# One attention stage rearranged: four heads' transposes in one group, the later heads' scores one unit later, one more weight's low part on GpSimd

## The chip, the cores and the metric

The kernel runs on one core of a Trainium2 chip. The metric is device time in microseconds (us). The kernel before took 406.2 us (median of three runs, 405.85 to 406.28).

## The reference

The program is one layer of a hybrid network on 256 tokens of width 1024. A wide projection feeds three mixers (softmax attention of 8 heads, a Mamba-2 scan, an mLSTM); their outputs are concatenated, projected and added, and a gated feed-forward part follows. Everything is float32.

```python
h = rmsnorm(x, norm1_w[l])
proj = jnp.einsum('bsd,dp->bsp', h, w_in[l])
(aq, ak, av, z, xbc, dt_raw, m_qk, m_v, m_o, m_i, m_f) = split_columns(proj, PROJ_SIZES)
aq = rmsnorm(aq.reshape(head_shape), q_norm_w[l])
ak = rmsnorm(ak.reshape(head_shape), k_norm_w[l])
y_att = moba_attention(aq, ak, av.reshape(head_shape))
y_ssm = mamba2_ssd(z, xbc, dt_raw, ...)
y_mlstm = mlstm_chunkwise(m_qk, m_v, m_o, m_i, m_f, ...)
mix = jnp.concatenate([y_att, y_ssm, y_mlstm], axis=-1)
x = x + jnp.einsum('bsm,md->bsd', mix, w_out[l])
x = x + conv_glu(rmsnorm(x, norm2_w[l]), ...)
```

With 256 tokens and blocks of 256 keys, the attention is plain causal attention. For each head it computes, for 256 queries, the softmax over the keys at or before the query, times the values.

## The kernel before, in words

Each large product is made from two parts of each float32 operand: a high part, rounded to the format that TensorE reads fast, and a low part, the remainder. The weights are cut into units of 128 x 2048, numbered in the order of use: units 0 to 23 of the input projection, 24 to 31 of the output projection (`U_OUT` = 24), then the feed-forward part. For every unit SyncE loads it into one of three slots, ScalarE rounds it (`whi`, `split` at L456), and VectorE subtracts (`wlo`, `split` at L923). For a short list of units, `POOL_UNITS` at L63, GpSimd does the subtraction instead (L416). A slot is loaded again when the low part of its unit is there.

TensorE runs the units in order. The work of the three mixers lies between them: for each engine, tables (`at`, `first_at`) name the jobs that follow (or, on ScalarE and VectorE, come ahead of the split in) a unit's turn. In turn u ScalarE and VectorE run `first_at` jobs, then the split of unit u + 2, then the `at` jobs. Each engine runs its list in order, and semaphores hold an instruction until its data are there.

The change is in the turns 20 to 23, where the gate z of the scan is projected (units 20 to 23) while the attention is computed:

- `s_out(h)`: TensorE makes the scores of head h in PSUM. `p_mask(h)` (VectorE, L1143 to L1146): adds the causal mask, takes the maximum of the 128 keys and of the 256 keys, and scales the two maxima by a constant, a 128 x 2 instruction at L1146 that releases `p_masked`. `p_exp(h)` (ScalarE, L626): the exponential. `p_scale(h)` (VectorE, L1150 and L1153): divides by the sum.
- `pT_out(h)` (TensorE, L1566): three transposes of the probabilities into PSUM. `pT_copy(h)` (ScalarE, L633): copies them to SBUF. `o_out(h)` (TensorE): probabilities times values. The first `o_out` waits until all eight heads are masked, since it writes a PSUM bank that the scores of the last heads occupied.
- `att_hi`, `att_lo`: high and low part of the attention's output, which unit 24 reads first.
- `z_low`, `z_sum`: ScalarE and VectorE take z out of PSUM. `m_norm`, `m_ssq`, `m_gate`: the last steps of the mLSTM.

PSUM banks are shared: scores of heads 4 to 7 and the transposes of heads 0 to 3 use the same four banks one after the other, which is what the waits in `s_out` and `pT_out` guard.

Of the kernel before, what the change touches and what calls it, by code (L numbers as in the profile page):

```python
# [34 lines left out]

def build(nc, A, out):
    _, T, D = A["x"].shape
    NT = T // P
    KD = D // P
    AW, DH = D // 2, 64  # L40
    AH = AW // DH
# [11 lines left out]
    assert (T, D, SH, AH, MH) == (256, 1024, 16, 8, 4) and FC % 2 == 0 and FJ % 2 == 1  # L53

    GROUPS, _, _ = columns(D, SH)
    NCONV = 5
    G_MV, G_AQ, G_AK, G_MO, G_AV, G_Z = 5, 6, 7, 8, 9, 10
    U_Z = 2 * G_Z

    U_OUT = 2 * len(GROUPS)  # L60
    U_FFN = U_OUT + len(OUT_PAIRS)
    SPLIT = (512, 400)
    POOL_UNITS = (5, 6, 7, 8, 9, 10, 12, U_FFN + 1)  # L63
    NR = 3

    with ExitStack() as ctx:
# [3 lines left out]
        def sem(name):  # L70
            return ctx.enter_context(nc.semaphore(name))
# [101 lines left out]
        C_G, C_ENM, C_WI = (96, 100), (104, 108), 112  # L173

        _, p_n2, p_scw, p_scb, p_mcw, p_mcb, p_mn, p_sn = 0, 8, 16, 64, 76, 108, 116, 120
        p_fcw, p_fcb, p_qn = P, P + 3 * FC, P + 4 * FC
        p_b3 = p_qn + 2
# [16 lines left out]
        s = type("Signals", (), {name: sem(name) for name in names})  # L194
# [43 lines left out]
        def score_home(h):  # L238

            return pj[0][:, h * 512:h * 512 + 384] if h < 2 else bank[h % 2 if h < 4 else h - 4][:, 0:384]  # L240

        def turned_p(h):

            return bank[(2, 3, 0, 1)[h % 4]][:, 0:384]
# [42 lines left out]
        def lo_ready(eng, u):  # L287
# [3 lines left out]
            elif isinstance(u, int) and u == 1:  # L291
                eng.wait_ge(s.w1_lo, 4)
            elif isinstance(u, int) and u in POOL_UNITS:
                eng.wait_ge(s.lo_pool, POOL_UNITS.index(u) + 1)
            elif isinstance(u, int):
                eng.wait_ge(s.lo_done, u - 1 - sum(v < u for v in POOL_UNITS))
            else:
                eng.wait_ge(s.lo_done, u + (-1 - len(POOL_UNITS)))

# [85 lines left out]
        def _(pool):  # L385
# [36 lines left out]
            nc.gpsimd.tensor_tensor(turned_b[0:16, 2 * P:3 * P], r_dec[:, 0:P], r_u[:, 0, 0:P], ALU.mult).then_inc(s.rows_sc, 1)  # L422
            for u in POOL_UNITS:
                if 5 < u < 10:
                    split(u)


            for u in POOL_UNITS:
                if 10 <= u < 13:
# [18 lines left out]
        def _(act):  # L448
# [215 lines left out]
            def at(slot, job, *args):  # L664
                jobs.setdefault(slot, []).append((job, args))

            def first_at(slot, job, *args):
                first_jobs.setdefault(slot, []).append((job, args))
# [54 lines left out]
                at(19, p_exp, h)  # L723
            for h in (2, 3):
                at(20, p_exp, h)
            first_at(21, pT_copy, 0)
            first_at(21, pT_copy, 1)
            at(21, z_low, 0)
            at(21, m_norm, 1)
            first_at(22, z_low, 1)  # L730
            at(22, exp_table)
            at(22, pT_copy, 2)
            at(22, z_low, 2)
            at(22, pT_copy, 3)
            at(22, p_exp, 4)
            at(22, p_exp, 5)
            at(23, att_hi, 0)
# [159 lines left out]
        def _(dve):  # L897
# [315 lines left out]
            def at(slot, job, *args):  # L1213
                jobs.setdefault(slot, []).append((job, args))

            def first_at(slot, job, *args):
                first_jobs.setdefault(slot, []).append((job, args))
# [53 lines left out]
            at(21, z_sum, 0)  # L1271
            at(21, m_gate, 0)
            at(21, m_ssq, 1)
            first_at(22, p_mask, 4)
            first_at(22, p_mask, 5)
            first_at(22, z_sum, 1)
            at(22, m_gate, 1)
            at(22, z_sum, 2)
            at(22, p_mask, 6)
            at(22, p_mask, 7)  # L1280
            at(22, p_scale, 4)
            at(22, p_scale, 5)
            at(22, att_lo, 0)
# [215 lines left out]
        def _(pe):  # L1499
# [65 lines left out]
            def transpose(dst, src, k=P):  # L1565
                return nc.tensor.transpose(dst, src, ident[0:k, 0:k])  # L1566

            def mm(dst, a, b, start=True, stop=True):
                return nc.tensor.matmul(dst, a, b, start=start, stop=stop)  # L1569
# [176 lines left out]
            def s_out(h):  # L1746
                pe.wait_ge(s.qk_normed, 2)
                if h < 2:
                    pe.wait_ge(s.mo_ready, 1)
                elif h in (4, 5):  # L1750
                    pe.wait_ge(s.p_masked, h - 1)
                elif h >= 6:
                    pe.wait_ge(s.pT_copied, h - 5)
                hp = slice(64 * (h % 2), 64 * (h % 2) + 64)
                q, k = qkT[hp, h // 2, :], qkT[hp, 4 + h // 2, :]
                mm(score_home(h)[:, 0:P], q[:, 0:P], k[:, 0:P])
                mm(score_home(h)[:, P:384], q[:, P:T], k).then_inc(s.s_ps, 1)

            def pT_out(h):

                pe.wait_ge(s.p_scaled, 2 * h + 2)
                if h == 0:
                    pe.wait_ge(s.y_added, 4)
                elif h in (2, 3):
                    pe.wait_ge(s.p_masked, h + 3)
                elif h == 4:
                    pe.wait_ge(s.att_lo, 2)
                elif h >= 6:
                    pe.wait_ge(s.mlT_lo, 2 * h - 10)
                for i in range(3):  # L1770
                    ins = transpose(turned_p(h)[:, i * P:(i + 1) * P], pr[h][:, i * P:(i + 1) * P])
                ins.then_inc(s.pT_ps, 1)
# [32 lines left out]
            def at(slot, job, *args):  # L1805
                jobs.setdefault(slot, []).append((job, args))
# [19 lines left out]
            for h in range(4):  # L1826
                at(18, s_out, h)
            for h in range(4):
                at(20 + h // 2 * 2, pT_out, h)
                at(21, s_out, h + 4)  # L1830
                at(23, o_out, h)
                at(24, pT_out, h + 4)
            for h in range(4, AH):
# [237 lines left out]
```

## Time and profile before

| | |
|---|---|
| median of three runs | 406.2 us (405.85 to 406.28) |
| profiled execution, its own time | 405.96 us |
| its span in the trace | 403.8 us |
| TensorE (PE) busy | 399.2 us, 99% |
| VectorE (DVE) busy | 306.5 us, 76% |
| ScalarE (ACT) busy | 258.5 us, 64% |
| GpSimd (POOL) busy | 48.2 us, 12% |
| TensorE's granted clock | 1.00 of full speed |

The profile shows one execution. PE is the matmul side of TensorE. The idle time of an engine that does not set the end costs nothing. In the timelines a start and a duration are given for each instruction, or for a run of equal ones; successive instructions of one engine overlap a little in the record, so the pace is read from start to start. The times in the rows count from the start of the span.

### The profile page before, as it was taken

The page shows a single profiled execution, that of the slowest core. Times are in us where ns is not written, and L with a number is a line of the kernel's source. Part 1 is how long each engine was busy: PE and PEld are TensorE (multiplying, and loading weights), DVE is VectorE, ACT ScalarE, POOL GpSimd, SP SyncE. Part 2 cuts the span into 40 slices and gives each one's busy share as a digit, 9 for nine tenths or more (in the row PEclk, how much of TensorE's full clock was granted, in tenths as well). Part 3 has the DMA queues.
Part 4 walks back from the last instruction along what each step waited for, and adds up shares of the span by engine and source line. Part 5 has one row for each costly group of instructions (what it writes and reads, how often), then busy time and mean ns, then how long its engine had stood idle before and what let it go on. Part 6 is the DMA issues. An engine that isn't in the chain of part 4 may idle for free.

```text
span 403.8 us, 5997 instructions
## 1 busy us (share of the span) xinstructions
PE 399.2 (99%) x2247; PEld 344.5 (85%) x2247; DVE 306.5 (76%) x445; ACT 258.5 (64%) x359; POOL 48.2 (12%) x30
## 2 busy tenths in 40 slices
PE   8999999999999999999999999999999999999996
PEld 8998888888888888888888888888888888888885
DVE  3999887679585889979666678976777667776775
ACT  5979848785599866897536485556553565535540
POOL 3107964421011000000004000000000000000000
PEclk9999999999999999999999999999999999999999
DMA  8864763774554423246554355656535565355202
GB/s 295 314 264 153 261 265 123 297 226 152 212 189 134 181 104 117 99 173 238 186 182 154 111 203 209 208 209 208 183 136 207 201 208 208 127 210 187 100 0 104
DMA packets 12643, 74.08 MB, mean 183 GB/s; under 512 B 1336, under 2 KB 2768, under 8 KB 4432
## 3 DMA queue, kind: packets, MB, share of 16 engines
q1 hardware_dynamic: 12616, 73.81, 51.0%
q8 instruction: 13, 0.21, 0.2%
q14 instruction: 6, 0.05, 0.0%
q10 hardware_dynamic: 8, 0.00, 0.0%
HBM read 72.74 MB, written 1.07 MB: 183 GB/s over the span
## 4 chain that ended last, share of the span: by engine, by line
PE 98%; DMA 1%; DVE 1%; issue 0%; ACT 0%; DVEq 0%; ACTq 0%
PE pj L1544 27%; PE pj L1545 15%; PE pj L1503 8%; PE pj L1505 8%; PE pj L1504 8%; PE mx L1569 6%; PE mx L1504 6%; PE mx L1505 6%; PE mx L1503 6%; PE mx L1544 3%; PE mx L1566 2%; PE pj L1547 2%; PE mx L1545 1%; DMA x_pad<-in_x 1%; PE pj L1614 1%; PE pj L1620 0%
## 5 line engine op out<-in xcount | busy, mean ns | idle before, releaser
L1544 PE MATMUL pj<-hT,whi 128*128 128x512 f32 x468 | 163.5, 392 | 0.0
L923 DVE TENSOR_TENSOR wlo<-w_b,whi 128x2048 fp32r<-128x2048 f32 x55 | 125.9, 2290 | 47.7 <-ACT whi L456 47.7
L1545 PE MATMUL pj<-hT,wlo 128*128 128x256 f32 x496 | 139.1, 281 | 0.0
L456 ACT CAST whi<-w_b 128x2048 fp32r<-128x2048 f32 x63 | 120.3, 1909 | 26.9 <-PE pj L1505 21.3
L1544 PEld LDWEIGHTS pj<-hT,whi 128*128 128x128 f32 x468 | 87.6, 187 | 19.0
L1545 PEld LDWEIGHTS pj<-hT,wlo 128*128 128x128 f32 x496 | 93.6, 189 | 1.6 <-issue 0.5
L416 POOL TENSOR_TENSOR wlo<-w_b,whi 128x2048 fp32r<-128x2048 f32 x8 | 37.1, 4632 | 115.2 <-ACT whi L456 96.8
L839 ACT COPY st_b<-pj 128x512 f32<-128x512 f32 x22 | 12.9, 587 | 40.4 <-PE pj L1545 40.4
L1503 PE MATMUL pj<-whi,hT 128*128 128x512 f32 x96 | 38.1, 397 | 0.0
L1505 PE MATMUL pj<-whi,hT 128*128 128x512 f32 x96 | 37.4, 390 | 0.0
L1504 PE MATMUL pj<-wlo,hT 128*128 128x512 f32 x96 | 37.4, 390 | 0.0
L1505 PE MATMUL mx<-whi,mixT_lo 128*128 128x512 f32 x86 | 33.6, 391 | 0.0
L1504 PE MATMUL mx<-wlo,mixT_hi 128*128 128x512 f32 x86 | 33.6, 391 | 0.0
L1503 PE MATMUL mx<-whi,mixT_hi 128*128 128x512 f32 x86 | 33.5, 389 | 0.0
L868 ACT ACTIVATE cb_b<-acc 128x512 f32<-128x512 f32 x10 | 6.3, 634 | 28.1 <-DVE acc L1426 28.1
L1410 DVE TENSOR_TENSOR mqkT<-st_b,pj 128x512 f32<-128x512 f32 x22 | 15.0, 684 | 11.5 <-ACT st_b L839 11.5
L1011 DVE SCALAR_TENSOR_TENSOR acc<-pj,par,acc 128x255 f32<-128x255 f32 (+2 forms) x42 | 18.2, 477 | 4.4 <-ACT acc L502 3.9
L1503 PEld LDWEIGHTS pj<-whi,hT 128*128 128x128 f32 x96 | 18.1, 188 | 3.8 <-issue 0.3
L1505 PEld LDWEIGHTS pj<-whi,hT 128*128 128x128 f32 x96 | 18.0, 188 | 3.8
L1504 PEld LDWEIGHTS pj<-wlo,hT 128*128 128x128 f32 x96 | 18.0, 188 | 3.5
L1426 DVE SCALAR_TENSOR_TENSOR acc<-gr,par,acc 128x255 f32<-128x255 f32 (+1 forms) x40 | 17.5, 480 | 2.4 <-ACT acc L844 1.2
L1503 PEld LDWEIGHTS mx<-whi,mixT_hi 128*128 128x128 f32 x86 | 16.1, 188 | 3.5
(281 smaller groups left out, 593.0 us busy)
## 6 DMA issues: line engine op xcount, KB each, us to landing
w_b<-in_w_in SPq DMA_DIRECT2D x23, 1024.0 KB, 4.8
w_b<-in_w_up SPq DMA_DIRECT2D x22, 1024.0 KB, 4.7
w_b<-in_w_down SPq DMA_DIRECT2D x11, 1024.0 KB, 4.7
w_b<-in_w_out SPq DMA_DIRECT2D x8, 1024.0 KB, 4.8
seg_b<-ld_rows SPq DMA_DIRECT2D x4, 512.0 KB, 6.5
x_pad<-in_x SPq DMA_DIRECT2D x2, 512.0 KB, 3.7
w_b<-in_w0c SPq DMA_DIRECT2D x1, 512.0 KB, 6.5
Wm_b<-m_rows_d SPq DMA_DIRECT2D x1, 512.0 KB, 5.5
```

The costliest lines, as they stand in the source:

```text
L416: nc.gpsimd.tensor_tensor(wlo[:, u % NR, :], wraw[:, u % NR, :], whi[:, u % NR, :].bitcast(F32), ALU.subtract).then_inc(s.lo_pool, 1)
L456: nc.scalar.copy(whi[:, slot, :], wraw[:, slot, :]).then_inc(s.hi_done, 1)
L923: nc.vector.tensor_tensor(wlo[:, slot, :], wraw[:, slot, :], whi[:, slot, :].bitcast(F32), ALU.subtract).then_inc(s.lo_done, 1)
L1011: ins = nc.vector.scalar_tensor_tensor(out=acc[:, b, i, back:T], in0=conv_block(g, b, i)[:, 0:T - back], scalar=par[:, w:w + 1], in1=acc[: ...
L1410: nc.vector.tensor_tensor(gv[:, h, :, :], low[:, h, :, :], high(h, 0), ALU.add).then_inc(s.summed, 1)
L1426: ins = nc.vector.scalar_tensor_tensor(out=acc[:, 0, k, back:T], in0=gr[:, k, 0:T - back], scalar=par[:, bass.ds(i * 2 + (p_fcw + FC * (2 ...
L1503: pe_mm(ps, a_hi, b_hi, start=start, stop=False, skip_group_check=shared)
L1504: pe_mm(ps, a_hi, b_lo, start=False, stop=False, skip_group_check=shared)
L1505: return pe_mm(ps, a_lo, b_hi, start=False, stop=stop, skip_group_check=shared)
L1544: ins = nc.tensor.matmul(ps, whi[:, slot, w], hT[:, k, :, :], start=k == 0, stop=False, skip_group_check=True)
L1545: ins = nc.tensor.matmul(ps[:, 0:T], wlo[:, slot, w], hT[:, k, 0, :], start=early, stop=k == KD - 1, skip_group_check=True)
L1569: return nc.tensor.matmul(dst, a, b, start=start, stop=stop)
```

## The change

The edit moves instructions and waits; it computes the same values.

- TensorE: `pT_out(0)` to `pT_out(3)` follow unit 21 together (before: heads 0 and 1 after unit 20, heads 2 and 3 after unit 22). `s_out(4)` to `s_out(7)` follow unit 22 (before: unit 21). The waits that guard the banks are set anew.
- ScalarE: the four `pT_copy` stand together at the head of turn 22, ahead of the rounding of unit 24.
- VectorE: `p_mask(4)` to `p_mask(7)` stand together, behind `z_sum(1)` and `m_gate(1)`; the subtraction of unit 24 is no longer on this engine.
- GpSimd: the subtraction of unit 24 (`U_OUT`).

```diff
-    POOL_UNITS = (5, 6, 7, 8, 9, 10, 12, U_FFN + 1)
+    POOL_UNITS = (5, 6, 7, 8, 9, 10, 12, U_OUT, U_FFN + 1)
...
-            first_at(21, pT_copy, 0)
-            first_at(21, pT_copy, 1)
...
+            for h in range(4):
+                first_at(22, pT_copy, h)
             at(22, exp_table)
-            at(22, pT_copy, 2)
             at(22, z_low, 2)
-            at(22, pT_copy, 3)
...
-            first_at(22, p_mask, 4)
-            first_at(22, p_mask, 5)
             first_at(22, z_sum, 1)
-            at(22, m_gate, 1)
+            first_at(22, m_gate, 1)
+            for h in range(4, AH):
+                at(22, p_mask, h)
             at(22, z_sum, 2)
-            at(22, p_mask, 6)
-            at(22, p_mask, 7)
...
-                elif h in (4, 5):
-                    pe.wait_ge(s.p_masked, h - 1)
-                elif h >= 6:
-                    pe.wait_ge(s.pT_copied, h - 5)
+                elif h >= 4:
+                    pe.wait_ge(s.pT_copied, min(h - 1, 4))
...
-                elif h in (2, 3):
-                    pe.wait_ge(s.p_masked, h + 3)
...
-                at(20 + h // 2 * 2, pT_out, h)
-                at(21, s_out, h + 4)
+                at(21, pT_out, h)
+                at(22, s_out, h + 4)
```

In the pieces below a row is an instruction (or a run of equal ones) with its tiles and the semaphores it waits for; lines after the edit have numbers lower by two to four.

ScalarE before, from the end of turn 20 to the rounding of unit 24 (`L633` is `pT_copy`, `L615` is `z_low`, the `L456` rows round units 23 and 24):

```order
L633 COPY xdt_b<-mx1 128x384 [waits pT_ps] x2
L456 CAST whi<-w_b 128x2048 [waits unit_done,wdma2]
L615 COPY sz_b<-pj0 128x512 [waits unit_done]
L642 ACTIVATE acc<-Wm_b 128x512 [waits h_ready]
L645 ACT_TABLE_LOAD
L645 ACTIVATE stat<-stat 128x4 [waits mnorm_ssq]
L615 COPY sz_b<-pj1 128x512 [waits unit_done]
L456 CAST whi<-w_b 128x2048 [waits unit_done,wdma0]
```

The same stretch after the edit:

```order
L456 CAST whi<-w_b 128x2048 [waits unit_done,wdma2]
L615 COPY sz_b<-pj0 128x512 [waits unit_done]
L642 ACTIVATE acc<-Wm_b 128x512 [waits h_ready]
L645 ACT_TABLE_LOAD
L645 ACTIVATE stat<-stat 128x4 [waits mnorm_ssq]
L615 COPY sz_b<-pj1 128x512 [waits unit_done]
L633 COPY xdt_b<-mx1 128x384 [waits pT_ps] x2
L633 COPY xdt_b<-mx0 128x384 [waits pT_ps] x2
L456 CAST whi<-w_b 128x2048 [waits unit_done,wdma0]
```

Two copies left the place ahead of the rounding of unit 23, and four now stand ahead of that of unit 24.

VectorE before, from the first late mask to the subtraction of unit 24 (`L1143` to `L1146` are one `p_mask`, `L1164` is `z_sum`):

```order
L1143 TENSOR_TENSOR cb_b<-mx0,cmask 128x384 [waits pT_ps,s_ps]
L1144 TENSOR_REDUCE sums<-cb_b 128x1 [waits vec]
L1145 TENSOR_REDUCE sums<-cb_b 128x1
L1146 TENSOR_SCALAR sums<-sums 128x2 [waits vec]
L1164 TENSOR_TENSOR sz_b<-pj1,sz_b 128x512 [waits z_low]
L923 TENSOR_TENSOR wlo<-w_b,whi 128x2048 [waits hi_done]
L1115 RECIPROCAL stat<-stat 128x4 [waits mo_ready,mnorm_rt]
L1117 TENSOR_TENSOR Wm_b<-Wm_b,stat 128x4x128 [waits vec]
L1118 TENSOR_TENSOR Wm_b<-Wm_b,so_b 128x4x128 [waits vec]
L1164 TENSOR_TENSOR sz_b<-pj0,sz_b 128x512 [waits z_low]
L1143 TENSOR_TENSOR xw_b<-mx1,cmask 128x384 [waits pT_ps,s_ps]
```

The same engine after the edit, from `z_sum(1)` on (lines two lower):

```order
L1162 TENSOR_TENSOR sz_b<-pj1,sz_b 128x512 [waits z_low]
L1113 RECIPROCAL stat<-stat 128x4 [waits mo_ready,mnorm_rt]
L1115 TENSOR_TENSOR Wm_b<-Wm_b,stat 128x4x128 [waits vec]
L1116 TENSOR_TENSOR Wm_b<-Wm_b,so_b 128x4x128 [waits vec]
L1141 TENSOR_TENSOR seg_b<-mx0,cmask 128x384 [waits y_ps,s_ps]
L1142 TENSOR_REDUCE sums<-seg_b 128x1 [waits vec]
L1143 TENSOR_REDUCE sums<-seg_b 128x1
L1144 TENSOR_SCALAR sums<-sums 128x2 [waits vec]
L1141 TENSOR_TENSOR cb_b<-mx0,cmask 128x384 [waits pT_ps,s_ps]
```

The subtraction is gone from between the masks, and the four masks stand behind the mLSTM's gate in one run.

TensorE before, behind unit 21 (`xbcT` is the tile of queries and keys; the last row opens unit 22):

```order
L1569 MATMUL mx0<-xbcT 128x128 [waits p_masked,qk_normed]
L1569 MATMUL mx0<-xbcT 128x256
L1569 MATMUL mx1<-xbcT 128x128 [waits pT_copied,qk_normed]
L1569 MATMUL mx1<-xbcT 128x256
L1569 MATMUL mx1<-xbcT 128x128 [waits pT_copied,qk_normed]
L1569 MATMUL mx1<-xbcT 128x256
L1545 MATMUL pj0<-hT,wlo 128x256 [waits lo_done,z_sum]
```

The same place after the edit (`L1562` is a transpose):

```order
L1562 MATMUL mx1<-ident,cb_b 128x128 [waits y_added,p_scaled]
L1562 MATMUL mx1<-ident,cb_b 128x128 x2
L1562 MATMUL mx1<-ident,xw_b 128x128 [waits p_scaled]
L1562 MATMUL mx1<-ident,xw_b 128x128 x2
L1562 MATMUL mx0<-ident,sz_b 128x128 [waits p_scaled]
L1562 MATMUL mx0<-ident,sz_b 128x128 x2
L1562 MATMUL mx0<-ident,sz_b 128x128 [waits p_scaled]
L1562 MATMUL mx0<-ident,sz_b 128x128 x2
L1541 MATMUL pj0<-hT,wlo 128x256 [waits lo_done,z_sum]
```

Twelve transposes stand where the scores of heads 4 to 7 stood; those scores come behind unit 22.

## Rows read from the trace of the kernel before

**Rows 1.** Waits of PE: line and releaser, total us, times, longest.
```profile
PE mx L1569 <- POOL ones L393: 1.1, 1, 1.1
```

**Rows 2.** Timeline of PE, units 21 to 24: start, duration (us), instruction.
```profile
151.83 1.68 PE L1569 MATMUL mx<-xbcT 64*128 64x128 f32 x16
153.44 0.39 PE L1545 MATMUL pj<-hT,wlo 128*128 128x256 f32 x1
...
159.11 0.82 PE L1566 MATMUL mx<-ident,sz_b 128*128 128x128 f32 x6
159.69 0.36 PE L1545 MATMUL pj<-hT,wlo 128*128 128x256 f32 x1
...
165.43 1.57 PE L1569 MATMUL mx<-xdt_b,xbcT 128*64 128x256 f32 x16
...
167.78 0.48 PE L1503 MATMUL pj<-whi,mixT_hi 128*128 128x512 f32 x1
```

**Rows 3.** Timeline of DVE, turns 21 to 23.
```profile
149.70 2.29 DVE L923 TENSOR_TENSOR wlo<-w_b,whi 128x2048 fp32r<-128x2048 f32 x1 [0.59 <-ACT whi L456]
151.91 0.68 DVE L1164 TENSOR_TENSOR sz_b<-pj,sz_b 128x512 f32<-128x512 f32 x1
...
154.84 0.56 DVE L1143 TENSOR_TENSOR seg_b<-mx,cmask 128x384 f32<-128x384 f32 x1
...
156.08 0.17 DVE L1146 TENSOR_SCALAR sums<-sums 128x2 f32<-128x2 f32 x1
156.16 0.56 DVE L1143 TENSOR_TENSOR cb_b<-mx,cmask 128x384 f32<-128x384 f32 x1
...
164.96 0.17 DVE L1146 TENSOR_SCALAR sums<-sums 128x2 f32<-128x2 f32 x1
...
166.80 0.42 DVE L1157 TENSOR_TENSOR mixT_lo<-mx,mixT_hi 128x256 fp32r<-128x256 f32 x1 [0.36 <-ACT mixT_hi L637]
```

**Rows 4.** Timeline of ACT, turns 20 to 22.
```profile
147.03 0.84 ACT L633 COPY xdt_b<-mx 128x384 f32<-128x384 f32 x2
147.76 1.91 ACT L456 CAST whi<-w_b 128x2048 fp32r<-128x2048 f32 x1
...
155.08 0.57 ACT L615 COPY sz_b<-pj 128x512 f32<-128x512 f32 x1
155.54 1.92 ACT L456 CAST whi<-w_b 128x2048 fp32r<-128x2048 f32 x1
```

**Rows 5.** Groups by line and shape, GpSimd: busy us, mean ns, idle before.
```profile
L416 POOL TENSOR_TENSOR wlo<-w_b,whi 128x2048 fp32r<-128x2048 f32 x8 | 37.1, 4632 | 115.2 <-ACT whi L456 96.8 <-DVE wlo L923 18.3
```

**Rows 6.** The same view, VectorE: two tile inputs, then one tile input.
```profile
L1118 DVE TENSOR_TENSOR Wm_b<-Wm_b,so_b 128x512 f32<-128x512 f32 x2 | 1.4, 693 | 0.1
...
L1177 DVE TENSOR_TENSOR sz_b<-sz_b 128x256 f32<-128x256 f32 x2 | 0.9, 426 | 0.1
...
L959 DVE TENSOR_SCALAR xdt_b<-xdt_b 16x512 f32<-16x512 f32 x1 | 0.4, 408 | 0.0
```

**Rows 7.** The same view, the last step of p_mask.
```profile
L1146 DVE TENSOR_SCALAR sums<-sums 128x2 f32<-128x2 f32 x8 | 1.4, 170 | 0.3
```

**Rows 8.** Line 1059 on VectorE: ns min/median/max, first and last start.
```profile
L1059 DVE TENSOR_TENSOR seg_b<-seg_b,cb_b x8: 678/684/1579, 89.8 to 129.5; 128x512 f32<-128x512 f32 x8
```

**Rows 9.** Timeline of GpSimd, two of its selects, equal in shape.
```profile
82.21 1.09 POOL L434 TENSOR_SCALAR_AFFINE_SELECT seg_b<-seg_b 128x1024 f32<-128x1024 f32 x1 [6.04 <-ACT seg_b L570]
89.37 1.47 POOL L434 TENSOR_SCALAR_AFFINE_SELECT seg_b<-seg_b 128x1024 f32<-128x1024 f32 x1 [6.07 <-ACT seg_b L570]
```

**Rows 10.** Timeline of DVE beside the second select.
```profile
88.66 1.23 DVE L1051 TENSOR_TENSOR xn<-xn,st_b 128x1024 f32<-128x1024 f32 x1
89.80 4.28 DVE L1059 TENSOR_TENSOR seg_b<-seg_b,cb_b 128x512 f32<-128x512 f32 x4
```

**Rows 11.** Timeline of GpSimd, one subtraction.
```profile
37.84 4.64 POOL L416 TENSOR_TENSOR wlo<-w_b,whi 128x2048 fp32r<-128x2048 f32 x1
```

**Rows 12.** Timeline of DVE beside it.
```profile
38.47 0.69 DVE L1002 TENSOR_TENSOR mx<-mx,so_b 128x512 f32<-128x512 f32 x1
```

## The prediction

> **What bounds the kernel now.** I read the page first: TensorE is busy for nearly the whole span. Then the waits of PE: one of 1.1 us, before the first matmul, and none in the stage that the edit touches [rows 1]. So nothing that merely shortens another engine's work can shorten the run, and what can lengthen it is a new wait of PE. I therefore read the timelines of PE, VectorE and ScalarE side by side from unit 21 to unit 24 and looked for the wait that ends last in the new order. PE's steps there [rows 2]: scores of heads 4 to 7 from 151.83 to 153.44 (1.61 us), unit 22 to 159.11 (5.67 us), six transposes to 159.69 (0.58 us), unit 23 to 165.43 (5.74 us), the products with the values and the mLSTM's transposes to 167.78, where unit 24 starts. The product at 165.43 is the one that waits for all eight masks; the last mask's last step started at 164.96 and took 0.17 us [rows 3], so it was in time by 0.3 us.
>
> **The change part by part.** Times count in the profiled execution, 405.96 us by its own clock; the median of the three runs is 0.24 us above it.
>
> TensorE's regrouping. The same 12 transposes and the same scores run in another order. Without the six transposes behind unit 20, unit 21 ends at 151.83 - 0.58 = 151.25; twelve transposes (2 x 0.58) bring PE to 152.41; unit 22 ends at 158.08; the scores end at 159.69, as before; unit 23 ends at 165.43. The sum is 0. One switch between transposes and the unit's matmuls goes. The trace does not price a switch by itself; the first matmul of unit 23 behind the transposes took 0.36 us in all [rows 2], so I bound the gain by 0 and about half of that, 0.2 us, and take 0.1.
>
> Data for these steps. Unit 22 needs `z_sum(0)`. Before, ScalarE made two copies ahead of rounding unit 23 (147.03 to 147.76 [rows 4]), and VectorE sat idle 0.59 us for that rounding before the subtraction at 149.70 [rows 3]. With the copies gone, this idle goes, and `z_sum(0)`, 151.91 plus 0.68 before, ends at 152.00. PE comes at 152.41: covered, by 0.4 us. If the cover failed, the price would be tenths of a microsecond.
>
> The four copies and the rounding of unit 24. `z_low(1)` started at 155.08 [rows 4] and hangs on the same VectorE chain, so it moves to 154.49; it holds ScalarE for 0.46 us (to the next start, 155.54). Four copies at 0.365 us each (two took 147.03 to 147.76) bring ScalarE to 156.41, and the rounding takes 1.92 us: it ends at 158.33. The scores behind unit 22 need the copies; PE comes there at 158.08, 1.6 us later than they end.
>
> The subtraction of unit 24. VectorE loses an instruction of 2.29 us, which no PE step waited for: a gain of 0. GpSimd takes it at 4.63 us [rows 5], from 158.33 to 162.96. Unit 24 starts at 167.78, so the data are early by 4.8 us. The slot is loaded again for unit 27 some 2.6 us later than before; SyncE's later loads queue behind it, and three units of PE work (over 16 us at the pace of rows 2) lie between: a cost of 0.
>
> What stands beside this subtraction is the term that decides. Head 4's scores are done at about 158.08 + 1.61/4 = 158.48. One `p_mask` takes 1.32 us (154.84 to 156.16), and its last step starts 1.24 us in (156.08) [rows 3]. So that step, the 128 x 2 `TENSOR_SCALAR`, comes up at 159.7, inside GpSimd's subtraction.
>
> The trace shows what such a meeting can do. Line 1059, a VectorE operation with two SBUF inputs, has a median of 684 ns and a longest of 1579 ns [rows 8]. The four that started at 89.80 took 4.28 us together, where four at the median take 2.74 us, and GpSimd's selects ran beside them [rows 9, 10]. The select itself took 1.47 instead of 1.09 us, when it started while VectorE's two-input L1051 still ran [rows 9, 10]. Each waited for the other to end. An operation with one input in PSUM and one in SBUF took its usual 0.69 us beside a GpSimd subtraction [rows 11, 12].
>
> Is the 128 x 2 step of the kind that waits? `TENSOR_SCALAR` reads one tile, and it is about twice as fast per element as a two-input operation: those need (693 - 426)/256 = 1.04 ns per element [rows 6], while from 2 to 512 elements `TENSOR_SCALAR` needs (408 - 170)/510 = 0.47 ns [rows 6, 7]. I infer that it reads two elements at a time over two paths, the second being the one that a two-input operation needs and on which L1059 met GpSimd. The 2-element instruction lies on the same line, but no row shows it beside GpSimd, so its price has two ends: 0, if it needs no second path (as rows 12), and a wait until GpSimd's end, if it does. The nearest row, line 1059, says the latter, and I take it.
>
> The Trainium skill, in "SBUF — State Buffer", section "Who interferes with whom", has a rule here: a VectorE instruction with two SBUF inputs, or one in a 2-port performance mode, and a GpSimd instruction exclude each other, and the later waits to the other's end. For two inputs the trace agrees, with 1579 against 684 ns. "Vector Engine (DVE) Microarchitecture Reference", section 5.1, adds that one-source operations in SBUF with only two elements per partition still run in the 2-port mode; no run here shows that yet. By these rules the sum is the one below; by rows 12, taken as the pattern, it is 0.
>
> The sum. Head 4's last step is released at 162.96. Heads 5, 6 and 7 follow at 1.32 us each, since each mask is a serial chain on VectorE and nothing of it was done ahead: head 7's last step starts at 162.96 + 3.96 = 166.92 and ends at 167.09. PE, ready at 165.4, starts the products with the values at 167.1 instead of 165.43: +1.67 us. Line 1059 resumed slightly ahead of the recorded end of GpSimd's select (a stretch of 0.9 us for an overlap of 1.04), so 1.5 to 1.7; I take 1.6. What is queued on VectorE behind the masks moves along: `z_sum(2)` (0.6 us to the next start), two `p_scale`, then `att_lo(0)`. From the last mask's last step (164.96) to `att_lo(0)` (166.80 less 0.36 idle) passed 1.48 us; with `z_sum(2)` in front `att_lo(0)` starts at 169.0 and ends at 169.4. Unit 24 would start at 167.78 + 1.6 = 169.4: level, a further wait of 0 to 0.2 us, within my range. The gain of TensorE's regrouping is lost in the wait. Result: 405.96 + 1.6 + 0.24 = 407.8 us. Its own range is 407.3 to 408.3.
>
> **The rivals.**
> Not slower: the small step is not held by GpSimd, since two elements are too little for the second path, or GpSimd's subtraction does not hold it throughout. For it: rows 12 show a VectorE operation at its usual time beside the same subtraction, and its place is the same. Against it: the line through rows 6 and 7. Then head 7 is masked at 158.5 + 4 x 1.32 = 163.8, 1.6 us ahead of PE, no wait arises, and the time is 406.2 - 0.1 = 406.1 us.
> Slower still: the rounding of unit 24 ends later than 158.33, for a chain on ScalarE that I have as too early. Every tenth adds a tenth, until GpSimd starts just ahead of head 4's last step at 159.7: 1.4 us more, or 409.2 us. Beyond that point the step runs first and a later head is held. For it: ScalarE's place hangs on a VectorE chain. Against it: all waits in that chain get shorter.
> Faster: GpSimd is harmless and the regrouping pays more than a switch of matmul kind. PE has no wait in this stage to give back, and my bound is 0.2 us; over 0.8 us has no source.
>
> **How the numbers follow.** 68% for the forecast (407.8), 24% for not slower (406.1), 6% for slower still (up to 409.2), 2% for faster. About 0.2%, 0.8 us, is what a measurement of this kernel can tell from no change; the forecast lies at twice that. So slower 74%, same 24%, faster 2%. The range has to reach to the second case: 405.9 to 408.6.
>
> **What would show it.** In the new profile: `TENSOR_SCALAR` of `p_mask(4)` lasting some 3 us instead of 0.17, ending with GpSimd's subtraction; PE idle for about 1.6 us before the products with the values, released by VectorE; the last mask at about 167. If all four of these steps last 0.17 us and PE has no wait, the premise on the second path is wrong. If GpSimd starts much after 158.4, my ScalarE chain is. If PE waits at unit 22's first matmul, it is `z_sum(0)` that I took as covered.

## The result, and the profile after

The changed kernel took 407.92 us (median of 6 runs, 407.65 to 408.87), the kernel before 406.17 us (median of 6 runs on the same chip, 405.85 to 406.36). The ratio is 1.0044, with a 95% interval from 1.0031 to 1.0058: slower, by 1.75 us. The forecast was 407.8 us. The profiled execution of the changed kernel took 407.81 us by its own clock, with a span of 405.8 us at a mean granted clock of 1.000; that of before took 405.96 us with a span of 403.8 us. Single executions of nearly every kernel here, in later runs the one before included, lie in two groups some 1 to 1.5 us apart, so a median of ten can fall between them, and where tenths matter the profile's own stage is compared.

PE's waits after the change: line, releaser, total us, times, longest. They answer to [rows 1].

```profile
PE mx L1565 <- DVE sums L1144: 1.6, 1, 1.6
PE mx L1565 <- POOL ones L393: 1.1, 1, 1.1
PE mx L1565 <- DVE rdiag L1336: 0.2, 1, 0.2
PE pj L1562 <- DMA x_pad<-in_x: 0.2, 1, 0.2
```

The first row is new, and it is the 1.6 us of the forecast. The 1.1 us were there before. The last two belong to the start of this execution, where the input is loaded (they end at 6.48 and 5.66 us): unit 0's first matmul started at 8.58 us here and at 8.38 before, so all later times of this trace are 0.20 us late for a reason outside the change. Unit 0's first matmul, before and after:

```profile
8.38 0.74 PE L1614 MATMUL pj<-hT,whi 128*128 128x256 f32 x4
```

```profile
8.58 0.74 PE L1610 MATMUL pj<-hT,whi 128*128 128x256 f32 x4
```

PE's timeline after the change (start, duration, instruction, and in brackets the idle time before it with its releaser), which answers to [rows 2]: the scores of heads 4 to 7, the first matmul of unit 23, the products with the values, the mLSTM's transposes, the first matmul of unit 24.

```profile
158.24 1.68 PE L1565 MATMUL mx<-xbcT 64*128 64x128 f32 x16
159.85 0.39 PE L1541 MATMUL pj<-hT,wlo 128*128 128x256 f32 x1
...
167.28 1.70 PE L1565 MATMUL mx<-xdt_b,xbcT 128*64 128x256 f32 x16 [1.59 <-DVE sums L1144]
168.91 1.10 PE L1562 MATMUL mx<-ident,Wm_b 128*128 128x128 f32 x8
169.77 0.48 PE L1499 MATMUL pj<-whi,mixT_hi 128*128 128x512 f32 x1
```

From unit 0's first matmul to these products it is 167.28 - 8.58 = 158.70 us; before, it was 165.43 - 8.38 = 157.05 us. This difference, free of the start, is the change's cost in the stage: 1.65 us. I use it for every experiment below.

VectorE's timeline in the same stretch, which answers to [rows 3]: the four steps of head 4's mask, the first step of head 5's, the last step of head 7's, and `att_lo(0)`.

```profile
159.20 0.56 DVE L1141 TENSOR_TENSOR seg_b<-mx,cmask 128x384 f32<-128x384 f32 x1 [1.76 <-PE mx L1565]
159.79 0.29 DVE L1142 TENSOR_REDUCE sums<-seg_b 128x1 f32<-128x128 f32 x1
159.99 0.41 DVE L1143 TENSOR_REDUCE sums<-seg_b 128x1 f32<-128x256 f32 x1
160.44 2.76 DVE L1144 TENSOR_SCALAR sums<-sums 128x2 f32<-128x2 f32 x1
163.11 0.55 DVE L1141 TENSOR_TENSOR cb_b<-mx,cmask 128x384 f32<-128x384 f32 x1
...
166.97 0.17 DVE L1144 TENSOR_SCALAR sums<-sums 128x2 f32<-128x2 f32 x1
...
168.96 0.42 DVE L1155 TENSOR_TENSOR mixT_lo<-mx,mixT_hi 128x256 fp32r<-128x256 f32 x1
```

And GpSimd's only work there, the subtraction of unit 24:

```profile
158.58 4.59 POOL L416 TENSOR_TENSOR wlo<-w_b,whi 128x2048 fp32r<-128x2048 f32 x1 [32.38 <-ACT whi L456]
```

The subtraction ends at 158.58 + 4.59 = 163.17 us. The scaling of two numbers per partition, 0.17 us elsewhere, lasts 2.76 us and ends at 163.20. The mask's first three steps run beside the same subtraction at their usual times. The same line, over the whole run (ns min/median/max, first and last start):

```profile
L1144 DVE TENSOR_SCALAR sums<-sums x8: 169/170/2760, 137.0 to 167.0; 128x2 f32<-128x2 f32 x8
```

One of eight is stretched. The group's mean (494 ns, against 170 before) tells that something is, but not that it is a single instruction, and VectorE's busy time (306.9 us, against 306.5) hardly moves.

### The profile page after: what moved, and what is told of

Its sections match the earlier page's. It is cut to its first block, busy times and chain, and to the rows that moved or that the text cites. A ratio compares the mean times of both kernels' runs of the same rounds, so it can differ in the third digit from the quotient of the medians.

```text
span 405.8 us, 5995 instructions
## 1 busy us (share of the span) xinstructions
PE 399.4 (98%) x2247; PEld 344.3 (85%) x2247; DVE 306.9 (76%) x444; ACT 258.7 (64%) x359; POOL 52.8 (13%) x31
## 4 chain that ended last, share of the span: by engine, by line
PE 96%; DVE 2%; issue 1%; POOL 1%; ACT 0%; POOLq 0%; ACTq 0%
PE pj L1540 26%; PE pj L1541 14%; PE pj L1499 8%; PE pj L1501 8%; PE pj L1500 8%; PE mx L1501 6%; PE mx L1500 6%; PE mx L1499 6%; PE mx L1565 6%; PE mx L1540 3%; PE mx L1562 2%; PE pj L1543 2%; PE mx L1541 1%; PE pj L1610 1%; PE pj L1620 0%
## 5 line engine op out<-in xcount | busy, mean ns | idle before, releaser
L921 DVE TENSOR_TENSOR wlo<-w_b,whi 128x2048 fp32r<-128x2048 f32 x54 | 123.6, 2290 | 47.2 <-ACT whi L456 47.2
L456 ACT CAST whi<-w_b 128x2048 fp32r<-128x2048 f32 x63 | 120.3, 1909 | 26.9 <-PE pj L1501 21.3
L416 POOL TENSOR_TENSOR wlo<-w_b,whi 128x2048 fp32r<-128x2048 f32 x9 | 41.6, 4627 | 112.4 <-ACT whi L456 94.1
```

The costliest lines, as they stand in the source:

```text
L416: nc.gpsimd.tensor_tensor(wlo[:, u % NR, :], wraw[:, u % NR, :], whi[:, u % NR, :].bitcast(F32), ALU.subtract).then_inc(s.lo_pool, 1)
L456: nc.scalar.copy(whi[:, slot, :], wraw[:, slot, :]).then_inc(s.hi_done, 1)
L921: nc.vector.tensor_tensor(wlo[:, slot, :], wraw[:, slot, :], whi[:, slot, :].bitcast(F32), ALU.subtract).then_inc(s.lo_done, 1)
```

## The experiments

Eight kernels, each timed in ten runs beside the kernel before, whose median was 406.17 us beside the first four and 406.56 us beside the last four; the ratio is not the quotient of the two medians. Theory T: GpSimd's subtraction holds head 4's 128x2 step, and the serial chain of four masks behind it carries the delay to the products. The main rival: the scores moved behind unit 22 leave too little time for four masks, whatever GpSimd does. In the table "products" is the time from unit 0's first matmul to the products with the values, against 157.05 us before, worked out from each profile.

| kernel | median us | ratio to before, 95% | products | PE waits for a mask |
|---|---|---|---|---|
| after (six runs) | 407.92 | 1.0031 to 1.0058 | 158.70 | 1.6 |
| unit 24's low part on VectorE | 406.90 | 1.0006 to 1.0033 | 157.66 | 0.5 |
| one-element steps | 406.34 | 0.9995 to 1.0020 | 157.05 | 0 |
| scale folded, in after | 407.12 | 0.9993 to 1.0022 | 157.04 | 0 |
| rounding first | 406.29 | 0.9993 to 1.0022 | 157.39 | 0 |
| GpSimd alone, in before | 407.82 | 1.0006 to 1.0044 | 158.39 | 1.3 |
| regrouping alone, rounding first | 406.60 | 0.9996 to 1.0033 | 157.28 | 0 |
| scale folded, in before | 406.09 | 0.9974 to 1.0005 | 157.05 | 0 |
| folded, rounding first | 406.41 | 0.9982 to 1.0016 | 157.03 | 0 |

**Unit 24's low part back on VectorE.** All else as in the changed kernel.

```diff
-    POOL_UNITS = (5, 6, 7, 8, 9, 10, 12, U_OUT, U_FFN + 1)
+    POOL_UNITS = (5, 6, 7, 8, 9, 10, 12, U_FFN + 1)
```

> The changed kernel with unit 24's subtraction back on VectorE, where it stands ahead of the four late masks. Theory (GpSimd's subtraction holds the 128 x 2 step): that step lasts 0.17 us for all heads. But the subtraction (2.29 us) now runs from ScalarE's rounding, 158.5, to 160.8, and four masks of 1.32 us end at 166.1: PE waits some 0.5 us before the products with the values, 406.7 us in all. Rival (the later scores alone make the masks late, whatever GpSimd does): the wait stays at 1.6 us, 407.9 us.

PE's wait for the mask shrinks to a third, and all 128x2 steps last 0.17 us. What is left is VectorE's own 2.29 us ahead of head 4's mask. VectorE's timeline (the subtraction, head 4's first step, head 7's last):

```profile
158.64 2.29 DVE L921 TENSOR_TENSOR wlo<-w_b,whi 128x2048 fp32r<-128x2048 f32 x1 [1.10 <-ACT whi L456]
160.85 0.55 DVE L1141 TENSOR_TENSOR seg_b<-mx,cmask 128x384 f32<-128x384 f32 x1
...
166.03 0.17 DVE L1144 TENSOR_SCALAR sums<-sums 128x2 f32<-128x2 f32 x1
```

PE, the products with the values:

```profile
166.35 1.61 PE L1565 MATMUL mx<-xdt_b,xbcT 128*64 128x256 f32 x16 [0.53 <-DVE sums L1144]
```

So GpSimd's part of the delay, set against this version, is 1.6 - 0.5 = 1.1 us. The rival, that the later scores alone make the wait, falls: it would have left all of it. But this kernel also shows that the regrouping with the late rounding has 0.5 us of its own when VectorE does the work.

**One-element steps.** The 128x2 step is issued as two of 128x1; nothing else differs from the changed kernel.

```diff
-                nc.vector.tensor_scalar(sums[:, h, 2:4], sums[:, h, 0:2], -SCALE_A, None, ALU.mult).then_inc(s.p_masked, 1)
+                mark(nc.vector.tensor_scalar(sums[:, h, 2:3], sums[:, h, 0:1], -SCALE_A, None, ALU.mult))
+                nc.vector.tensor_scalar(sums[:, h, 3:4], sums[:, h, 1:2], -SCALE_A, None, ALU.mult).then_inc(s.p_masked, 1)
```

> The changed kernel with the 128 x 2 step of every mask written as two 128 x 1 steps. GpSimd still makes unit 24's low part. Theory: a single element gives nothing to read over a second path, so neither step is held; each lasts about 0.15 us, the masks end at about 164.9, PE does not wait, 406.1 us. Rival 1 (VectorE is slowed by GpSimd whatever it runs, or any such step is held): the first step of head 4 lasts some 2.7 us as before, and the time is 408.0 us or a little more. Rival 2 (the later scores alone): 407.9 us or more.

GpSimd and VectorE (the two steps of head 4, then the last one of head 7):

```profile
158.77 4.61 POOL L416 TENSOR_TENSOR wlo<-w_b,whi 128x2048 fp32r<-128x2048 f32 x1 [32.58 <-ACT whi L456]
```

```profile
160.42 0.16 DVE L1144 TENSOR_SCALAR sums<-sums 128x1 f32<-128x1 f32 x1
160.49 0.14 DVE L1145 TENSOR_SCALAR sums<-sums 128x1 f32<-128x1 f32 x1
...
164.57 0.14 DVE L1145 TENSOR_SCALAR sums<-sums 128x1 f32<-128x1 f32 x1
```

PE, unit 0's first matmul and the products with the values:

```profile
8.55 0.73 PE L1611 MATMUL pj<-hT,whi 128*128 128x256 f32 x4
...
165.60 1.57 PE L1566 MATMUL mx<-xdt_b,xbcT 128*64 128x256 f32 x16
```

The same operation, on the same tile and at the same place in GpSimd's subtraction, is held with two elements and not with one. The wait is gone with GpSimd's work unchanged. This is the experiment that decides: the whole 1.65 us is the hold.

**Scale folded into the mask.** The factor moves into the masking step (`scalar_tensor_tensor`, one input in PSUM), the reductions take the minimum, and the exponential's scale becomes -1. The 128x2 step is gone. It was run in the changed kernel and, to price the edit itself, in the kernel before.

```diff
-                    nc.scalar.activation(pr[h][:, a:b], pr[h][:, a:b], ACT.Exp, scale=SCALE_A,
+                    nc.scalar.activation(pr[h][:, a:b], pr[h][:, a:b], ACT.Exp, scale=-1.0,
...
-                link(nc.vector.tensor_tensor(p, score_home(h), cmask[:, :], ALU.add))
-                mark(nc.vector.tensor_reduce(sums[:, h, 0:1], p[:, 0:P], AX.X, ALU.max))
-                link(nc.vector.tensor_reduce(sums[:, h, 1:2], p[:, P:384], AX.X, ALU.max))
-                nc.vector.tensor_scalar(sums[:, h, 2:4], sums[:, h, 0:2], -SCALE_A, None, ALU.mult).then_inc(s.p_masked, 1)
+                link(nc.vector.scalar_tensor_tensor(out=p, in0=score_home(h), scalar=-SCALE_A, in1=cmask[:, :], op0=ALU.mult, op1=ALU.subtract))
+                mark(nc.vector.tensor_reduce(sums[:, h, 2:3], p[:, 0:P], AX.X, ALU.min))
+                nc.vector.tensor_reduce(sums[:, h, 3:4], p[:, P:384], AX.X, ALU.min).then_inc(s.p_masked, 1)
```

> The changed kernel without the 128 x 2 step: the mask's first operation multiplies the scores by minus the constant and subtracts the mask, the reductions take the minimum, which is then the bias of the exponential. Theory: all that is left of a mask beside GpSimd has one SBUF input; a mask takes 1.24 us, the last ends at about 164.2, PE does not wait, 406.0 us. Rival (any VectorE work beside GpSimd suffers): a mask's first operation or its reductions are stretched by up to 2.7 us and the time is 407.5 to 408.

> The kernel before with the mask's constant folded into its first operation (no 128 x 2 step), for all eight heads; nothing else. Theory (PE has no wait in this stage to give back): each mask is shorter by some 0.2 us on VectorE and the time stays, 406.1 us. Rival (the shorter masks free something that the trace of before doesn't show): 405.5 us.

In the changed kernel the stage is as T says: no wait, and the products at 157.04 us. The four masks run without a stretch beside GpSimd (158.57 to 163.16 us), and the last one ends at 163.95 + 0.41 = 164.36 us. GpSimd, then head 4's mask and the last step of head 7's:

```profile
158.57 4.59 POOL L416 TENSOR_TENSOR wlo<-w_b,whi 128x2048 fp32r<-128x2048 f32 x1 [31.76 <-ACT whi L456]
```

```profile
159.81 0.56 DVE L1141 SCALAR_TENSOR_TENSOR seg_b<-mx,cmask 128x384 f32<-128x384 f32 x1 [2.39 <-PE mx L1564]
160.41 0.29 DVE L1142 TENSOR_REDUCE sums<-seg_b 128x1 f32<-128x128 f32 x1
160.61 0.41 DVE L1143 TENSOR_REDUCE sums<-seg_b 128x1 f32<-128x256 f32 x1
...
163.95 0.41 DVE L1143 TENSOR_REDUCE sums<-seg_b 128x1 f32<-128x256 f32 x1
```

The median, 407.12 us, is not what I expected: of ten runs three took 405.44 to 405.62 us and seven 406.91 to 407.70. The profiled one is the longest of them (407.70 us), and its span is 2.2 us above that of before (406.0 and 403.8), none of it in the stage. PE waited 0.8 us ahead of unit 0's first matmul, 150 us before the edited stage:

```profile
PE pj L1609 <- ACT hT L768: 0.8, 1, 0.8
```

And SyncE's last wait, for the store of the output, took 3.4 us, against 1.9 before: 1.5 us at the very end. Why the store took longer is open, and where the six other long runs lost their time no profile shows. In the kernel before, the same edit made no difference, and no wait stood in the stage before or after it: a shorter VectorE chain is worth nothing where PE does not wait for it.

**Rounding first.** ScalarE rounds unit 24 ahead of the four copies, so GpSimd starts earlier.

```diff
-                first_at(22, pT_copy, h)
+                at(22, pT_copy, h)
```

> The changed kernel with ScalarE's rounding of unit 24 ahead of the four copies instead of behind them. The 128 x 2 step stays, GpSimd's subtraction starts 1.5 us earlier and ends at about 161.7. Theory: head 4's step is held to that moment, 1.3 instead of 2.7 us; the masks end 1.4 to 1.5 us earlier, at about 165.7, and PE waits 0 to 0.2 us: 406.2 us. Rival (the masks' lateness has another source): the wait stays at 1.6 us, 407.9 us; if the copies are then late for the scores, up to 408.2.

GpSimd, then head 4's held step and head 7's last:

```profile
156.79 4.80 POOL L416 TENSOR_TENSOR wlo<-w_b,whi 128x2048 fp32r<-128x2048 f32 x1 [30.86 <-ACT whi L456]
```

```profile
160.16 1.45 DVE L1144 TENSOR_SCALAR sums<-sums 128x2 f32<-128x2 f32 x1
...
165.37 0.17 DVE L1144 TENSOR_SCALAR sums<-sums 128x2 f32<-128x2 f32 x1
```

GpSimd ends at 161.59 us, the step at 161.61 us. Counted from unit 0's first matmul (8.30 us here), GpSimd ends 1.30 us sooner than in the changed kernel, and the hold is shorter by 1.31 us: T gives the size, not only the sign. PE has no wait on a mask. The scores took 1.92 instead of 1.68 us:

```profile
157.99 1.92 PE L1565 MATMUL mx<-xbcT 64*128 64x128 f32 x16
```

I put this down to copies that came slightly late: here the four copies ended at 158.22 us, after the scores' start at 157.99, while in the last experiment, with the same order, they ended at 157.62, ahead of the scores' start at 158.00, and the scores took 1.69 us. The products are 0.34 us later than before; the 0.1 us that the scores leave over have no shown cause.

**GpSimd alone.** The kernel before, with nothing but unit 24's low part moved to GpSimd.

```diff
-    POOL_UNITS = (5, 6, 7, 8, 9, 10, 12, U_FFN + 1)
+    POOL_UNITS = (5, 6, 7, 8, 9, 10, 12, U_OUT, U_FFN + 1)
```

> The kernel before with one edit alone: unit 24's subtraction on GpSimd. Order and masks as before. Theory (a VectorE instruction that needs the second read path waits for GpSimd's end): GpSimd runs from ScalarE's rounding, 157.5, to 162.1; on VectorE the mLSTM's gate, an operation with two SBUF inputs, comes up at 158.3 and is held to 162.1, about 3.8 us; the masks of heads 6 and 7 stand behind it and end at 166.6 to 166.7; PE waits 1.2 us: 407.4 us. Rival (only the 128 x 2 step is held): the gate takes 0.69 us, the masks are in time, 406.2 us.

In this order another VectorE operation comes up in GpSimd's time, one with two SBUF inputs:

```profile
157.80 4.61 POOL L416 TENSOR_TENSOR wlo<-w_b,whi 128x2048 fp32r<-128x2048 f32 x1 [31.52 <-ACT whi L456]
```

```profile
158.35 0.17 DVE L1115 RECIPROCAL stat<-stat 128x4 f32<-128x4 f32 x1
158.55 4.41 DVE L1117 TENSOR_TENSOR Wm_b<-Wm_b,stat 128x512 f32<-128x512 f32 x1
163.00 0.69 DVE L1118 TENSOR_TENSOR Wm_b<-Wm_b,so_b 128x512 f32<-128x512 f32 x1
...
166.75 0.17 DVE L1146 TENSOR_SCALAR sums<-sums 128x2 f32<-128x2 f32 x1
```

L1117 takes 4.41 us instead of 0.69 and ends 0.55 us behind GpSimd (162.41 us), about the length of its own work, as if it had been held from its start and run at the end. The `RECIPROCAL` of 128x4 ahead of it, inside the same subtraction, took its usual 0.17 us, so being small and reading SBUF is not enough to be held. The masks of heads 6 and 7 are queued behind L1117, and PE waits 1.3 us before the products:

```profile
167.06 1.61 PE L1569 MATMUL mx<-xdt_b,xbcT 128*64 128x256 f32 x16 [1.28 <-DVE sums L1146]
```

So the slowdown needs no regrouping: the move to GpSimd alone makes it, and only the operation that is hit changes.

**The regrouping alone,** with unit 24 on VectorE and its rounding first, on the changed kernel.

```diff
-    POOL_UNITS = (5, 6, 7, 8, 9, 10, 12, U_OUT, U_FFN + 1)
+    POOL_UNITS = (5, 6, 7, 8, 9, 10, 12, U_FFN + 1)
...
-                first_at(22, pT_copy, h)
+                at(22, pT_copy, h)
```

> The regrouping without GpSimd: the changed kernel with unit 24's subtraction on VectorE and ScalarE's rounding of unit 24 ahead of the four copies. Theory (the regrouping costs nothing and gives at most 0.2 us): the subtraction runs on VectorE from 157.1 to 159.3, the four masks end at 164.6, PE does not wait: 406.1 us, 406.0 at best. Rival (the regrouping itself makes the masks late): a wait of 0.5 us or more, 406.7 to 407.9 us.

No PE wait in the stage; the products are 0.23 us later than before, and the time cannot be told from before's. The scores again took 1.92 us, with the copies ending at 158.33 us, after the scores' start at 158.10.

**Folded and rounding first,** on the changed kernel: no 128x2 step to hold, and an early start of GpSimd. The folding is the edit shown above, and with it:

```diff
-                first_at(22, pT_copy, h)
+                at(22, pT_copy, h)
```

> The changed kernel with both mends: no 128 x 2 step, and the rounding of unit 24 ahead of the copies; GpSimd keeps unit 24. Theory: nothing is held, PE does not wait, 406.0 us, with the regrouping's 0 to 0.2 us as the only gain: no difference from before. Rival (the regrouping frees more once the masks are free): 405.5 us or less.

PE, unit 0's first matmul, the scores of heads 4 to 7, and the products with the values:

```profile
8.35 0.74 PE L1609 MATMUL pj<-hT,whi 128*128 128x256 f32 x4
...
158.00 1.69 PE L1564 MATMUL mx<-xbcT 64*128 64x128 f32 x16
...
165.38 1.57 PE L1564 MATMUL mx<-xdt_b,xbcT 128*64 128x256 f32 x16
```

Products at 157.03 us, ratio 0.9999. It is the form of the change that the runs point to, and it does not beat the kernel before: with the hold removed, regrouping and GpSimd's help bring 0.02 us.

## Why the prediction was right, point by point

- **Its step on GpSimd's subtraction** (158.33 to 162.96 us) came at 158.58 to 163.17; less the 0.20 us of the start, it is within 0.05. ScalarE's chain of four copies and the rounding was sized right.
- **The held step.** I inferred from two slopes that `TENSOR_SCALAR` reads over two paths, and chose the bound of line 1059 over that of [rows 12]. Shown: 2.76 us (I wrote some 3), its end 0.03 us behind GpSimd's, and the one-element version unheld. Not shown: the two paths themselves; they are the reading that fits which steps were held. My argument for two elements was also weaker than I put it: the line of the slopes was drawn through the two-element instruction and one other, so that it "lies on the same line" said nothing. No row showed a two-element step beside GpSimd, so by the rows alone the right one of the two bounds was a bet that came off. The Trainium skill, in "Vector Engine (DVE) Microarchitecture Reference", section 5.1, says that two elements per partition, with one source in SBUF, run in the 2-port mode; the trace agrees now, with 2.76 against 0.17 us for two, and 0.16 us, unheld, for one.
- **The mask came up later** than I said: at 159.20 instead of 158.48 us, so 0.5 us later when the start is taken off. I had taken the first quarter of the scores as head 4's end and no time from PE's last matmul to VectorE's first step. It changed nothing, since the step was held to GpSimd's end anyway; had GpSimd been harmless, the last mask would still have been early (164.57 us against PE's 165.60 in the one-element kernel).
- **The serial chain behind it.** The last step was predicted at 166.92 us and measured at 166.97. That agrees better than it should: less the 0.20 us of the start it came 0.15 us early, since the held step ended with GpSimd's subtraction and did not start its 0.17 us there. In return PE started 0.14 us after the last step's end (167.14 and 167.28; 0.15 and 0.14 us in the two other kernels where it waited), for which I had taken nothing. The two errors cancel, which is luck; the products started 1.65 us later (1.5 to 1.7 predicted, 1.6 taken).
- **Regrouping.** I took 0.1 us of gain out of 0 to 0.2. The one-element and the folded versions, without any wait, put the products at 157.05 us (one-element) and 157.04 and 157.03 us (folded) against 157.05 us: the gain is 0.
- **Unit 24** started 1.99 us later than before: 0.20 of the start, 1.65 of the wait, and 0.14 inside the products, which took 1.70 instead of 1.57 us. I had allowed 0 to 0.2 us for `att_lo(0)`; the trace names no wait on it. So the 0.14 us have no shown cause; where PE waited less (low part on VectorE, GpSimd alone) the products took 1.61 us.
- **The rivals.** "Not slower" falls with the 2.76 us, "slower still" with GpSimd's start at 158.58 us, "faster" with the regrouping's 0. The total agrees to 0.1 us (407.8 and 407.92); the profiled execution is 1.85 us above that of before by its own clock and its span 2.0 us, of which the stage is 1.65, the start 0.20 and the products 0.14.

## What to carry to other kernels

When work is moved to GpSimd to relieve VectorE, list what VectorE runs in those microseconds, and look for operations with two SBUF inputs and for `TENSOR_SCALAR` steps in SBUF, even one of two elements per partition (the only size that was tried here): the price is not the instruction's length but what is left of GpSimd's, and it moves the whole serial chain behind it. An operation with a PSUM input, a reduction and a step of one element ran beside GpSimd undisturbed here. In all ten traces 703 VectorE instructions began inside one of GpSimd's subtractions, and three were held: the two 128x2 steps (2.76 and 1.45 us) and the gate's L1117 (4.41 us). And an engine that nobody waits for is not worth relieving: in the order of the kernel before, VectorE's 2.29 us had no price on PE's path; in the new order, with the late rounding, they had one of 0.5 us.

## What the runs showed of the hardware that I had not expected

Splitting an instruction into two made the stage 1.65 us faster; when I made the prediction I had not thought of it.

GpSimd's subtraction took 4.80 and 4.81 us in the two kernels where it follows the early rounding (rounding first; folded, rounding first) and started 0.36 us before the end of VectorE's two-input gate operation (L1116), and 4.59 to 4.66 us everywhere else. So it seems to have been held too, by about 0.2 us.

The end of the run moved with no edit near it: SyncE's last wait, for the store of the output, took 1.9 us in the profiles of six kernels, before and after among them, 2.5 us in the one-element kernel, and 3.4 to 3.5 us in three (low part on VectorE, scale folded in after, GpSimd alone). Why is open. Up to 1.6 us, as much as the effect under study, can so come from outside the stage.
